# A hybrid attention and mLSTM layer on 8 cores: two moves in the order of work on the way back

**Profile.** How to read it: one execution, slowest core, us unless ns; L and a number is a source line. 1 busy time by engine, 2 the same in 40 slices (tenths; PEclk the granted TensorE clock), 3 DMA queues, 4 the chain that set the end, 5 groups by cost and what they waited for, 6 DMA issues and landing times.

```text
span 1342.9 us, 26783 instructions; the slowest of 8 cores (1321.7 to 1342.9 us)
## 1 busy us (share of the span) xinstructions
PE 1130.1 (84%) x9376; PEld 821.9 (61%) x9376; DVE 636.4 (47%) x1241; ACT 577.0 (43%) x1147; POOL 426.4 (32%) x434
## 2 busy tenths in 40 slices
PE   0369888899987798888657777799999999999996
PEld 0248777788654455454344555486776868678683
DVE  3447778887443444445466655532222323222231
ACT  2367666676554464655435555321221212112120
POOL 2516766776432210000124434121231312123102
PEclk9979999999998899899759989899999999999998
DMA  9965784542799655611786875321020201101000
GB/s 284 238 220 174 207 232 158 176 155 80 128 143 140 133 118 97 155 56 57 211 287 185 296 249 171 118 107 32 32 64 1 64 6 58 48 17 63 1 33 32
DMA packets 47266, 168.78 MB, mean 126 GB/s; under 512 B 5280, under 2 KB 13088, under 8 KB 44192
## 3 DMA queue, kind: packets, MB, share of 16 engines
q1 hardware_dynamic: 40656, 126.81, 28.8%
q0 software_dynamic: 4752, 24.53, 12.8%
q10 hardware_dynamic: 1728, 15.73, 3.6%
HBM read 162.06 MB, written 46.82 MB: 156 GB/s over the span
## 4 chain that ended last, share of the span: by engine, by line
PE 60%; DVE 10%; issue 9%; DMA 9%; ACT 8%; POOL 4%; SPq 1%; DVEq 0%; ACTq 0%; POOLq 0%
PE psum L931 23%; PE psum L953 11%; PE psum L628 6%; DMA x<-xp 3%; PE psum L881 3%; PE psum L716 2%; PE psum L608 2%; PE psum L703 2%; DVE cv L1379 2%; PE psum L611 2%; DMA qT_s<-qT_own 2%; DMA m_t<-m 2%; POOL xs L1788 2%; PE psum L749 1%; PE psum L747 1%
## 5 line engine op out<-in xcount | busy, mean ns | idle before, releaser
L931 PE MATMUL psum<-hfT,Wfi 128*128 128x256 bf16 x2816 | 312.8, 273 | 3.1 <-DVE hfT L1692 3.1
L931 PEld LDWEIGHTS psum<-hfT,Wfi 128*128 128x128 bf16 x2816 | 275.8, 98 | 37.6 <-issue 3.8
L1728 DVE TENSOR_TENSOR gu<-psum,sg 128x256 bf16<-128x256 f32 x176 | 73.2, 423 | 210.8 <-ACT sg L1291 210.0
L1291 ACT ACTIVATE sg<-psum 128x256 f32<-128x256 f32 x176 | 65.9, 383 | 232.2 <-PE psum L931 229.4
L1788 POOL TENSOR_SCALAR xs<-x,st 128x1024 f16<-128x1024 f32 x55 | 159.3, 2897 | 9.8 <-POOL st L1782 9.8
L953 PE MATMUL psum<-Wfo,gu 128*128 128x512 bf16 x704 | 153.3, 379 | 0.0
L628 PE MATMUL psum<-hT,Wk 128*128 128x258 bf16 x1024 | 130.8, 284 | 8.3 <-DVE cv L1382 5.9
L953 PEld LDWEIGHTS psum<-Wfo,gu 128*128 128x128 bf16 x704 | 68.9, 98 | 81.3
L628 PEld LDWEIGHTS psum<-hT,Wk 128*128 128x128 bf16 x1024 | 101.2, 101 | 25.0 <-issue 9.1
L594 PE MATMUL psum<-ident_h,xs 128*128 128x128 f16 x512 | 42.5, 232 | 67.9 <-POOL xs L1788 51.5
L1939 POOL TENSOR_TENSOR xb<-tt,xb 128x1024 f32<-128x1024 f32 x12 | 28.1, 2346 | 224.8 <-DVE tt L1751 224.8
(11 more groups left out here) (245 smaller groups left out, 1873.4 us busy)
## 6 DMA issues: line engine op xcount, KB each, us to landing
x<-xp SPq DMA_DIRECT2D x67, 512.0 KB, 5.0
wm<-w_mod SPq DMA_DIRECT2D x32, 512.0 KB, 4.3
wfi_s<-w_fi POOLq DMA_DIRECT2D x16, 704.0 KB, 17.7
Wfi<-wfi_s ACTq DMA_DIRECT2D x8, 1408.0 KB, 9.8
xb<-xp SPq DMA_DIRECT2D x16, 512.0 KB, 4.9
out<-oo SPq DMA_DIRECT2D x16, 512.0 KB, 3.0
x_s<-xb SPq DMA_DIRECT2D x13, 512.0 KB, 3.9
Wfo<-wfo_s SPq DMA_DIRECT2D x2, 2816.0 KB, 18.0
```

The lines of the kernel that those rows point to most:

```text
L931: ins = pe.matmul(banks[m % 4][:, half * 256:(half + 1) * 256], lhsT=Wfi[kc][:, c0:c0 + 128], rhs=hfT_ring[gi % 2][:, kc, :], start=(kc == ...
L1291: act.activation(out=sg_ring[m % 3], in_=banks[m % 4][:, 0:256], func=AF.Silu).then_inc(s_sg, 1)
L1728: dve.tensor_tensor(out=gu[f], in0=banks[m % 4][:, 256:512], in1=sg_ring[m % 3], op=ALU.mult).then_inc(s_gu, 1)
```

**Timings so far.**

| | before |
|---|---|
| time, median of 3 runs | 1345.6 us (1344.4 to 1348.34) |
| profiled execution | 1344.46 us, span of its slowest core 1342.9 us |
| spans of the 8 cores | 1321.7 to 1342.9 us |
| PE busy over the span | 1130.1 us (84%) |
| DVE, ACT, POOL busy | 636.4, 577.0, 426.4 us |
| projections on the way back (L881) | first matmul at 707.2 us, last at 858.4 us |
| PE busy from 860 to 1343 us (feed-forward) | 469.16 of 483 us |

**Reference program.**

```python
# per layer, x: (2, 8192, 1024); mLSTM: 4 heads of 128, chunks of 128
att = rms_norm(banded_attention(q_a, k_a, v_a, sink), g_attn_out)
h_fwd = mlstm_chunkwise(qm, km, vm, i_f, f_f)
h_bwd = flip(mlstm_chunkwise(flip(qm), flip(km), flip(vm), flip(i_b), flip(f_b)))
h_m = rms_norm(h_fwd + h_bwd, g_mlstm_out)
h_m = sigmoid(o_m) * h_m
x = x + gate1 * (concatenate([att, h_m]) @ w_out)
hff = rms_norm(x, g_norm2) * (1.0 + scale2) + shift2
gte, up = split(hff @ w_ffn_in, 2)
x = x + gate2 * ((silu(gte) * up) @ w_ffn_out)
out = rms_norm(x, g_final)
# inside mlstm_chunkwise, for one chunk:
sc = (qc @ kc.T) * exp(dlog - m_t)                 # decays between the rows of the chunk
num = sc @ vc + exp(g - m_t) * (qc @ c_prev)       # c_prev: state of the chunks before
c_new = decay * c_st + inj * (kc.T @ vc)           # keys times values
```

**Change tried.** In the list of the way back, piece E of a block moves ahead of hs of the block two above it; on ACT, which has both, the exponential Em so comes before the gated norm. Piece op moves from the end of a pass to right behind hT, ahead of kvb; on PE and on DVE the output projection so comes before keys times values, and the PSUM pairs of these two pieces are swapped. No instruction is added or taken away.

```diff
     L = []
     for n in range(NT - 1, -3, -1):
+        if n >= 0:
+            L.append(("E", n))
         if n + 2 < NT:
             L.append(("hs", n + 2))
         if n >= 0:
-            L += [("E", n), ("bq", n)]
+            L.append(("bq", n))
         if 0 <= n + 1 < NT:
             L += [("Rf", n + 1), ("Rb", n + 1)]
         if n >= 0:
             L.append(("S", n))
         if n + 2 < NT:
-            L.append(("hT", n + 2))
+            L += [("hT", n + 2), ("op", n + 2)]
         if n >= 0:
             L.append(("kvb", n))
         if n == -1:
             L.append(("fs", 1))
         if 0 <= n + 1 < NT:
             L += [("sq", n + 1), ("rs", n + 1)]
-        if n + 2 < NT:
-            L.append(("op", n + 2))
         if n == -1:
             L += [("fx", 1), ("xt", 16, 1), ("fs", 0)]
```

**After the run.** Change in run time: -1.0%.

The changed kernel takes 1336.84 us (median of 5 runs), against 1346.13 us for the kernel before in the same runs; the ratio is 0.990, 95% interval 0.9876 to 0.9923. One of the five, 1435.88 us with one die at a lower clock, is not in the ratio; the median of the other four (1330.88 to 1337.43) is 1335.5 us. The profiled execution took 1336.84 us, the span of its slowest core, again core 1, 1335.3 us.

A forecast was written before the change was run, and what follows sets the result against it. The prediction took a loop of waits through several engines, with no engine full, to bound the way back; about 7 us from shorter steps plus 5 us from the clock gave 1333.5 us, range 1325 to 1341.

The forecast's parts named there:

- The new step: Way back, per row block: Em's end, hm, other exponential, projection, keys times values, E's matmuls and Em take 9.0 us against 9.55.
- the feed-forward stage only starts earlier: Feed-forward stage behind the way back: bound by PE, so it only starts earlier; no separate size given.
- The rival that keeps slow: Way back: DVE's Cb late, forward readout waits 1 us more, clock drops; 11 us a step, about 1353 us; slower given 0.04.
- The 5 us for the clock: Way back: shorter idle gaps spare some of four or so steps slowed by TensorE's clock, 1.5 us each, another 5 us.
- the step's share: Way back: the shorter step saves 0.5 us for each of some 14 steps, about 7 us.

**Why the prediction was right, and where it was off.**

**The main cause.** A step of the way back, from one exponential of the decays (Em) to the next, takes 9.55 us before, where nothing stretches it. The kernel became 9.3 us faster by the medians (1336.84 us against 1346.13; ratio 0.990) mainly because both loops of waits that closed this step were opened together, and the next one closes it in 8.97 us. One loop ran from the readout over DVE's sums, ACT's squares, POOL's rstd and the gated norm to the exponential of the decays, which frees the readout's PSUM pair. The other ran from the same readout over DVE's clearing of the forward pair, the output projection and the matmuls of the decays to the same exponential. With the exponential moved ahead of the gated norm alone, the step took 9.51 us and the kernel 1347.0 us against 1347.24: nothing. With the projection moved alone, the step took 9.53 us (the kernel 1340.7 us, for another reason, below). With both, 8.97 us. From the last 12 of the 15 steps that is 12 x 0.58 = 7.0 us; from the first exponential to the last the stage took 152.0 us against 160.7, 8.7 us less.

**The new step was predicted right.** The prediction added the operations of the new loop (exponential, gated norm, other exponential, projection, keys times values, matmuls of the decays) from their rows to 9.0 us, and the trace has just these behind one another, 8.97 us. What made the sum good is that it followed who hands a PSUM pair to whom. That the two old loops were equally long, so that either move alone leaves the step as it was, the prediction did not say, and its sum for both moves did not need it.

**That the feed-forward stage only starts earlier was right.** Its first matmul came at 853.6 us, not 862.3, and from it to the start of the last took 451.0 us against 449.9.

**The rival that keeps slow did not come about.** It had the backward state late behind the projection, a step of 11 us and a time of 1353 us; with its own 11 us, ten steps longer by 1.45 us make about 1360. DVE's add of the projection does hold up PE, 4.9 us in six times on the slowest core, but in front of the matmuls of the query decays, beside the loop: a step with such a wait of 0.83 us took 8.97 us like the others.

**The 5 us for the clock were mis-sized.** The prediction gave about seven of its twelve microseconds to the step and five to projections that would be spared TensorE's half clock. The old slow projections did go: behind an idle time of mostly 1.5 us in front of the projection they had made steps of 10.9 to 11.5 us, two to five on a core, and the clean step now takes 8.97 us time after time. But what the last 12 steps took beyond 12 clean ones went from 6.3 us only to 6.0. In the place of the old stretches stand two or three steps on a core in which PE waits for a forward state (the state of the chunks before, loaded for each block), 6.5 us on the average core against 1.9 before. The time thus came out near the forecast with the step's share as predicted, almost nothing from the clock, and 1.4 us from the first three steps, which the prediction had not set apart.

The 129 KB of such a state are issued on the same queue right behind a group of queries, keys and values of 2 MB. In the worst step of the slowest core the clock falls to 0.50 behind the wait, and the projection takes 4.81 us in place of 3.61. With the two later groups cut to a sixteenth (that kernel leaves out the rest of their data), the changed kernel had no step longer than 9.13 us among the last 12 on any core, the mean clock from 720 to 810 us was 1.00 on all of them, and the 12 steps took 107.8 us against 113.6. The kernel took 1330.6 us, ratio 0.9877 to the kernel before, whose interval overlaps that of the whole groups. The same cut left the kernel before where it was (ratio 0.9995).

A transfer that was just in time had become a wait. The first state behind the first of these groups took 9.7 us before, on the average of the 8 cores, and was needed 10.1 us after its issue; now it took 10.5 us and was needed 9.2 us after its issue. The shorter steps, with those at half clock gone, are one part of that. The earlier projection is another: the state's load is issued behind the store of the projection's sum, and so closer behind the group, 3.8 us after its last issue on the average core and no longer 4.5. With the projection moved alone, at a step of 9.53 us, PE already waited 3.9 us for states on the average core. The prediction did not ask for the DMA queue.

The Trainium skill, DMA: Bandwidth & Descriptors, section Queues, rings and completion order, says that on each DMA engine descriptors are consumed in the order of the ring, while a later one may finish its write before an earlier one. The trace fits in part: the load of 129 KB was under way for 11.88 us behind the group, where 5.5 is the median, but a load issued 4.1 us ahead of the group took 10.0 us as well. On the average core the load in that place took 9.5 us, and 5.3 with the small groups, so the order of the queue is not the whole cause; whether another place or queue would have spared the wait no run shows. The page TensorE: Matmul & The Clock Gate of the Trainium skill, section HAM oscillation — how this bites in real kernels, tells that waits for transfers between groups of matmuls let the clock fall again and again; the run of the changed kernel with small groups agrees, with 1.00 on all cores once the waits were gone. They are not the only cause here: in the kernel before, three cores had no such wait and a mean clock of 0.94.

**The projection's move alone takes most of what the clock had cost.** With that move alone the kernel took 1340.7 us against 1347.24 and the clean step stayed at 9.53 us, while the 12 steps fell from 120.9 to 116.9 us. Its mean clock was no higher (0.91 to 0.98 against 0.94 to 0.98), so there the slow spells were mostly taken out of the loop that closes the step, not avoided. By the whole kernel this move is so worth much by itself (ratio 0.9946, against 0.990 with both); it is the step that needs both.

**What to carry to other kernels.**

When a step is closed by a loop of waits, look for a second loop of nearly the same length before moving a piece: opening one of two tied loops leaves the step as long as it was, and the sum that counts is that of the longest loop left after both are opened. Where, as here, the order of the pieces also hands out the buffers, ask of each piece whose read frees its buffer, and take that reader's time into the sum. And when a step gets shorter, ask of each transfer issued inside it, above all of a small one close to a burst, whether it still lands in time: here a state that took 10.5 us was needed after 9.2.

**What the runs showed of the hardware that was not expected.**

With the later groups of queries, keys and values cut to a sixteenth, a clean step of the changed kernel is steady to 0.01 us: 8.97 or 8.98 in nearly all of the last 12 steps on all 8 cores. And the clock of TensorE held 1.00 for the whole stretch of 90 us on every core in that run, although PE still stood idle for 0.4 to 0.8 us in front of nearly every projection and for 0.8 us in front of most matmuls of the query decays. In the kernel before, the idle time in front of the projection was 1.53 us both at 747.28 us, where the projection then took 5.22 us, and at 758.40 us, where it took 3.61: the same wait went with a clock of 0.57 in one step (748 to 751 us) and of 1.00 in another (757 to 763 us), and which steps are hit differs from core to core. Lastly, a load of 129 KB took 9.5 us on the average core of the changed kernel although it was issued 3 to 10 us ahead of the core's own 2 MB group, and 5.3 us with the groups of all cores cut: being ahead in the queue did not make it fast.
